# One place per head: values, transposes, scores and turns of neighbouring heads moved together in a two-block transformer kernel

## The chip, the core and the metric

The kernel runs on one core of one Trainium2 chip. The metric is device microseconds of one execution. The core has five engines that run on their own instruction streams and meet at semaphores: TensorE (PE in the rows; PEld is its weight loads), VectorE (DVE), ScalarE (ACT), GpSimd (POOL) and SyncE (SP), which here starts the weight transfers.

## What is computed

A sequence of 256 tokens with 2048 channels goes through a first block (four mixers and a feed-forward network) and then through two layers of a second block. The change touches only the attention part of these two layers:

```python
def second_block(x, ...):
    for l in range(DEPTH_2):                       # 2 layers
        h = rmsnorm_2(x, attn_norm[l])
        proj = h @ w_in[l]
        c_q, c_kv, k_rope, rq, rk, rv, rg = jnp.split(proj, split_pts, axis=-1)
        a = mla_attention(c_q, c_kv, k_rope, ...)   # 8 heads, softmax(q k^T) v, causal
        r = retention(rq, rk, rv, rg, cos, sin)     # 8 heads, (q k^T * decay) v, groupnorm, silu gate
        mixed = jnp.concatenate([rmsnorm_2(a, beta_attn[l]), r * beta_ret[l]], axis=-1)
        x = x + mixed @ w_o[l]
        h = rmsnorm_2(x, mlp_norm[l])
        x = x + jnp.square(jax.nn.relu(h @ w_up[l])) @ w_down[l]
    return rmsnorm_2(x, final_norm)
```

## The kernel before

**Panels.** Every large product streams its weights from HBM in panels. A panel of the attention part holds two k-tiles of 1024 columns (1 MB). ScalarE rounds it to the high part `whi` (L2058, two buffers, waits until TensorE has freed the buffer, `pan`), VectorE subtracts to get the low part `wlo` (L2979, `low(p)`), and TensorE multiplies in 24 matmuls of 128x512 (L1421): 16 with the high part, then 8 with the low part. The panels of a layer are numbered p = 0 to 63. The groups that matter are `rk` (24 to 31), `rv` (32 to 39), `rg` (40 to 47) and `o0` (48 to 55). The last panel of a group is ordered by output bank: (n0, r0), (n0, r1), (n1, r0), (n1, r1), six matmuls each. `rk`, `rv` and `rg` add into the same four PSUM banks, X, so the first matmuls of `rv` and `rg` wait until the group before has been copied out. Rows r0 go out on ScalarE (`rows_out`, L2065, semaphore `evA`), rows r1 on VectorE (L2990, `evD`), two copies of 128x512 each.

**Places.** The head work is small and is put between these matmuls. A panel has three places, `between(p, 0)`, `(p, 1)` and `(p, 2)`: in an ordinary panel after 8 matmuls, after 16 (before the low part), and after all 24; in the last panel of a group after 6, 18 and 24. Places are numbered q = 3 * (p - 24) + pos. The functions `mla_turn`, `ret_turn`, `mix_turn` and the offsets behind them say at which q each piece of each head is written, and all three engines that take part read the same functions:

- attention head m: scores on TensorE (L1313, L1315), masked and reduced on VectorE (L3044, L3047), exponential on ScalarE one place later (L2115), transposes of the probabilities on TensorE (L1324) and their copy on VectorE (L3054), values on TensorE (L1345 to L1347), normalised on VectorE (L3062);
- `mla_squares`, `mla_root` (L2142, a square root on ScalarE) and `mla_scaled` (L3103) follow the last attention head by fixed offsets;
- retention head h: transposes of query and key (L1293, L1294), copied out by ScalarE (`transposed`, L2108), with the decay matrix of that head computed by ScalarE right behind (`decays`, L2122, an exponential); scores (L1308, L1309), weighted on VectorE (L3041, L3042); values (again L1345 to L1347), moments on VectorE (L3068), copied out by ScalarE (`head_out`, L2127);
- `mix_turned(b)`: four transposes (L624) of the mixed activations.

All four are fp32 products or transposes. Each engine works in program order, so a piece that waits holds back everything behind it on its engine. The order inside one place is the order of the loops in `between` for TensorE and in the `slot(q)` of ScalarE and VectorE.

Of the kernel before, what the change touches and what calls it, by code (L numbers as in the profile page):

```python
# [186 lines left out]


def mla_turn(m):
    return 2 + 5 * m  # L190


def ret_turn(h):
    return 45 + 3 * h


def mix_turn(b):
    return 57 + 3 * b


MLA_SCORES, MLA_PROBS, MLA_VALUES = 2, 5, 7
RET_SCORES, RET_VALUES = 2, 4
LATENT_TURN, RET_MIX_TURN = (10, 2), (50, 2)
FFN_TURNS = {(60, 0): 0, (60, 2): 1, (61, 1): 2, (62, 0): 3}

# [40 lines left out]
def build(nc, A, out, place, n_const):  # L246
    with ExitStack() as ctx:
# [177 lines left out]
        def psum(bank, n=512, rows=P, at=0):  # L425
            return ps[0:rows, bank, at:at + n]
# [164 lines left out]
        def _(pe):  # L591
# [28 lines left out]
            def turn_tiles(tile, b, bank):  # L620

                for j in range(2):
                    for r in range(RT):
                        last = tr(psum(bank, P, at=SEQ * j + P * r), tile(2 * b + j, r), ident)  # L624
                last.then_inc(sig["tr"], 1)
# [9 lines left out]
            def turn_chunk(at, sums, n):  # L635

                pe.wait_ge(sig["resid"], sums["resid"] + n + 1)
                if n >= 2:
                    pe.wait_ge(sig["xt"], at["xt"] + 2 * n - 2)
                for b in (2 * n, 2 * n + 1):  # L640
                    turn_tiles(x_tile, b, 4 + b % 4)
# [16 lines left out]
            def up(norm_at, even=0, between=None, chunk=None):  # L658
# [6 lines left out]
                def group(Q, g4, bank, wait_tiles, first=False, between=None):  # L665
                    for u in range(4):
# [27 lines left out]
                        if first and chunk and u < 2:  # L694
                            chunk(u + 2)

                group(Q, at["upd"], even, False, first=True, between=between)
                group(Q + 1, at["upd"] + 4, odd, False)
                with pe.Fori(1, 8) as i:
# [553 lines left out]
            for layer in range(DEPTH2):  # L1253
# [14 lines left out]
                def evicted(name, r, n):  # L1268

                    ev = "evD" if r else "evA"  # L1270
                    pe.wait_ge(sig[ev], at[ev] + GROUP[name]["ev"] + n + 1)

                def rope_turns():
                    evicted("kv1", 0, 1)
                    evicted("kv1", 1, 1)
                    pe.wait_ge(sig["rope"], rope["rope"] + 1)
                    for j in range(HEADS2 // 2):
                        for r in range(RT):
                            tr(psum(Y + 3 - j // 2, P, at=SEQ * (j % 2) + r * P), qrope[:, r, j * P:(j + 1) * P], ident)
                    for r in range(RT):  # L1280
                        last = tr(psum(Y, P, DR, at=r * P), proj[:, r, C_KR:C_KR + DR], ident)
                    last.then_inc(sig["tT"], 1)

                def head_transposes(h):
                    if h:

                        pe.wait_ge(sig["evT"], heads["evT"] + h)
                    else:
                        pe.wait_ge(sig["rope"], rope["rope"] + 2)
                    for r in range(RT):  # L1290
                        q = proj[:, r, C_RQ + h * P:C_RQ + (h + 1) * P]
                        k = proj[:, r, C_RK + h * P:C_RK + (h + 1) * P]
                        tr(psum(Y, P, at=r * P), q, ident)  # L1293
                        last = tr(psum(Y, P, at=SEQ + r * P), k, ident)  # L1294
                    last.then_inc(sig["tT"], 1)
# [23 lines left out]
                def prob_transposes(m):  # L1319
                    pe.wait_ge(sig["pr"], heads["pr"] + m + 1)  # L1320
                    if m:
                        pe.wait_ge(sig["pt"], heads["pt"] + m)
                    for b in range(3):
                        last = tr(psum(Y + 2, P, at=b * P), prob[:, b * P:(b + 1) * P], ident)  # L1324
                    last.then_inc(sig["xp"], 1)

                def head_values(i):
                    h = i % 8
                    if i < 8:
                        pe.wait_ge(sig["pt"], heads["pt"] + i + 1)  # L1330
                        p = probT
                        v = [kv[:, r, h, DN:2 * DN] for r in range(RT)]
                    else:
                        pe.wait_ge(sig["dS"], heads["dS"] + i + 1)
                        p = soft[:, i % 2, :]
                        v = [proj[:, r, C_RV + h * P:C_RV + (h + 1) * P] for r in range(RT)]

                    if 1 <= i <= 8:
                        pe.wait_ge(sig["oq"], heads["oq"] + i)
                    if i == 8:  # L1340
                        evicted("rv", 0, 1)
                        evicted("rv", 1, 1)
                    if i > 8:
                        pe.wait_ge(sig["oo"], heads["oo"] + i - 8)
                    mm(psum(Y + 3, P), p[:, 0:P], v[0], start=True, stop=True)  # L1345
                    mm(psum(Y + 3, P, at=P), p[:, P:SEQ], v[0], start=True, stop=False)
                    mm(psum(Y + 3, P, at=P), p[:, SEQ:384], v[1], start=False, stop=True).then_inc(sig["vv"], 1)  # L1347

                def mix_turned(b):
                    if b == 0:  # L1350
                        pe.wait_ge(sig["mla"], mixed["mla"] + 1)
                        pe.wait_ge(sig["pt"], heads["pt"] + 8)
                    elif b < 4:
                        pe.wait_ge(sig["xt"], mixed["xt"] + b)
                    if b < 4:
                        turn_tiles(lambda k, r: qn[:, r, k, :], b, Y + 2)
                    else:
                        turn_tiles(lambda k, r: proj[:, r, C_RQ + (k - 8) * P:C_RQ + (k - 7) * P], b, X + b - 4)

                def latents():  # L1360

                    pe.wait_ge(sig["rsr"], lora["rsr"] + 1)
                    for n in range(3):
                        turn_tiles(lambda k, r: proj[:, r, k * P:(k + 1) * P], n, X + n)

                def between(p, pos):

                    q = 3 * (p - HEAD_PANEL) + pos
                    if (p, pos) == (0, 2) and layer:
                        pe.wait_ge(sig["resid"], add_o["resid"])  # L1370
                        for b in range(4, 8):
                            turn_tiles(x_tile, b, Y + b - 4)
                    if p in (1, 2) and pos == 2 and not layer:
                        turn_chunk(pre, sums, p + 1)
                    if (p, pos) == LATENT_TURN:
                        latents()
                    if q == mla_turn(0):
                        rope_turns()
                    for i in range(8):
                        if q == ret_turn(i):  # L1380
                            head_transposes(i)
                    for i in range(8):
                        if q == mla_turn(i) + MLA_SCORES:
                            head_scores(i)
                        if q == ret_turn(i) + RET_SCORES:
                            head_scores(8 + i)
                    for i in range(8):
                        if q == mla_turn(i) + MLA_PROBS:
                            prob_transposes(i)
                    for i in range(8):  # L1390
                        if q == mla_turn(i) + MLA_VALUES:
                            head_values(i)
                        if q == ret_turn(i) + RET_VALUES:
                            head_values(8 + i)
                    for b in range(4):
                        if q == mix_turn(b):
                            mix_turned(b)
                    if (p, pos) == RET_MIX_TURN:
                        pe.wait_ge(sig["ret"], mixed["ret"] + 1)
                        for r in range(RT):  # L1400
                            evicted("rg", r, 1)
                        for b in range(4, 8):
                            mix_turned(b)
                    if (p, pos) in FFN_TURNS:
                        b = FFN_TURNS[p, pos]
                        if b == 0:

                            pe.wait_ge(sig["resid"], add_o["resid"] + 2)
                        turn_tiles(x_tile, b, Y + b)
# [2043 lines left out]
```

## Time and profile before

| what | value |
|---|---|
| median of 3 runs | 3266.09 us (3265.69 to 3267.18) |
| the profiled execution | 3266.15 us |
| its span, first to last instruction | 3264.4 us |
| TensorE busy | 3239.4 us, 99% of the span |
| VectorE busy | 2141.8 us, 66% |
| ScalarE busy | 1554.7 us, 48% |
| chain that ended last | 96% TensorE |
| granted TensorE clock, mean | 0.999 |

The busy time of TensorE is modelled from pipelined matmuls, so it says that the engine was nearly always supplied, and not how well each matmul ran. The start of one instruction to the start of the next is the better measure of what a piece costs. The attention groups rk, rv and rg lie at 1231 to 1398 us in the first layer and at about 2300 to 2468 us in the second.

### The profile page before, as it was taken

What the parts mean: (1) busy time and instruction counts of PE and PEld (TensorE: products, weight loads), DVE (VectorE), ACT (ScalarE), POOL (GpSimd) and SP (SyncE); (2) the same over time, 40 slices, a digit from 0 to 9 for tenths busy, and PEclk for the clock granted to TensorE, in tenths of its full rate; (3) what the DMA queues carried; (4) which work ended last, traced back from release to release, by engine and by line L of the source; (5) the groups of instructions that cost most, each with busy time, mean ns of one, the idle gap of its engine ahead of it and who ended that gap; (6) DMA issues with size and microseconds to landing.
All of it is one profiled execution on the core that took longest, in us unless ns stands there. A gap on an engine that the chain in (4) does not pass through costs nothing.

```text
span 3264.4 us, 45496 instructions
## 1 busy us (share of the span) xinstructions
PE 3239.4 (99%) x17258; PEld 2795.1 (86%) x17258; DVE 2141.8 (66%) x2513; ACT 1554.7 (48%) x1815; POOL 267.5 (8%) x211
## 2 busy tenths in 40 slices
PE   8999999999999999999999999999999999999999
PEld 8999888888888888888888888888888888888887
DVE  8898665555555656555555688884656555568887
ACT  5345454344444544544434455554444544345555
POOL 6422000000000025000000000001410000000000
PEclk9999999999999999999999999999999999999999
DMA  7544565555555555455555565655545565556564
GB/s 212 166 130 156 192 206 181 193 191 185 193 193 193 171 169 182 147 186 180 181 193 192 182 205 194 201 180 173 186 144 179 193 193 186 187 186 200 194 204 155
DMA packets 249327, 598.65 MB, mean 183 GB/s; under 512 B 22296, under 2 KB 64248, under 8 KB 248184
## 3 DMA queue, kind: packets, MB, share of 16 engines
q1 hardware_dynamic: 248056, 591.17, 56.1%
q0 software_dynamic: 768, 5.24, 0.4%
q8 instruction: 83, 1.36, 0.2%
q10 hardware_dynamic: 384, 0.58, 0.0%
q14 instruction: 36, 0.29, 0.0%
HBM read 594.86 MB, written 2.10 MB: 183 GB/s over the span
## 4 chain that ended last, share of the span: by engine, by line
PE 96%; DVE 3%; ACT 1%; DVEq 0%; issue 0%; DMA 0%; SPq 0%; ACTq 0%
PE ps L1166 27%; PE ps L681 21%; PE ps L1421 18%; PE ps L687 11%; PE ps L1118 4%; PE ps L1069 3%; PE ps L755 2%; PE ps L763 2%; PE ps L756 2%; PE ps L1478 1%; PE ps L624 1%; PE ps L1473 1%; DVE wlo L2295 1%; PE ps L1315 0%; PE ps L1313 0%
## 5 line engine op out<-in xcount | busy, mean ns | idle before, releaser
L2295 DVE TENSOR_TENSOR wlo<-raw,whi 128x2048 fp32r<-128x2048 f32 (+1 forms) x425 | 973.2, 2290 | 587.9 <-ACT whi L1591 587.4
L1591 ACT CAST whi<-raw 128x2048 fp32r<-128x2048 f32 x425 | 805.7, 1896 | 495.1 <-PE ps L687 426.1
L681 PE MATMUL ps<-xT,whi 128*128 128x512 f32 x3072 | 733.6, 391 | 1.4 <-DVE xT L2313 1.1
L681 PEld LDWEIGHTS ps<-xT,whi 128*128 128x128 f32 x3072 | 564.6, 188 | 111.6 <-issue 1.3
L1166 PE MATMUL ps<-whi,stage 128*128 128x512 f32 x2592 | 619.8, 389 | 0.0
L1166 PEld LDWEIGHTS ps<-whi,stage 128*128 128x128 f32 x2592 | 486.2, 188 | 100.7
L1421 PE MATMUL ps<-whi,xT 128*128 128x512 f32 (+1 forms) x1792 | 444.1, 389 | 1.1 <-DVE wlo L2979 0.9
L687 PEld LDWEIGHTS ps<-xT,wlo 128*128 128x128 f32 x3072 | 393.9, 191 | 15.0
L687 PE MATMUL ps<-xT,wlo 128*128 128x256 f32 x3072 | 398.5, 283 | 0.0
L2979 DVE TENSOR_TENSOR wlo<-raw,whi 128x2048 fp32r<-128x2048 f32 (+3 forms) x126 | 276.0, 2191 | 170.5 <-ACT whi L2058 170.5
L1421 PEld LDWEIGHTS ps<-whi,xT 128*128 128x128 f32 x1792 | 326.2, 188 | 63.4 <-issue 1.7
L1986 ACT CAST stage<-big 128x256 fp32r (+3 forms) x384 | 134.1, 397 | 475.5 <-PE ps L1166 402.1
L2058 ACT CAST whi<-raw 128x2048 fp32r<-128x2048 f32 (+3 forms) x125 | 224.3, 1794 | 252.6 <-PE ps L1421 226.6
L1166 PE MATMUL ps<-wlo,stage 128*128 128x512 f32 x1296 | 326.0, 389 | 0.0
L1166 PEld LDWEIGHTS ps<-wlo,stage 128*128 128x128 f32 x1296 | 243.1, 188 | 51.2 <-DVE wlo L2295 0.8
L1421 PE MATMUL ps<-wlo,xT 128*128 128x512 f32 (+1 forms) x896 | 235.9, 388 | 0.0
L2872 DVE TENSOR_TENSOR stage<-big,stage 128x256 fp32r<-128x256 f32 (+1 forms) x384 | 146.3, 418 | 86.7 <-ACT stage L1986 86.2
L1421 PEld LDWEIGHTS ps<-wlo,xT 128*128 128x128 f32 x896 | 164.4, 188 | 31.5
L1650 ACT COPY up_lo<-ps 128x256 f32<-128x256 f32 x192 | 71.5, 373 | 171.8 <-PE ps L687 106.3
L755 PE MATMUL ps<-xT,whi 128*128 128x272 f32 x560 | 145.6, 294 | 1.4 <-issue 1.4
L756 PE MATMUL ps<-xT,whi 128*128 128x272 f32 x560 | 142.2, 287 | 0.0
L755 PEld LDWEIGHTS ps<-xT,whi 128*128 128x128 f32 x560 | 105.2, 188 | 6.3 <-issue 6.0
(489 smaller groups left out, 2874.2 us busy)
## 6 DMA issues: line engine op xcount, KB each, us to landing
raw<-in_mlp_w SPq DMA_DIRECT2D x128, 1024.0 KB, 5.1
raw<-in_w_up SPq DMA_DIRECT2D x128, 1024.0 KB, 5.2
raw<-in_w_down SPq DMA_DIRECT2D x128, 1024.0 KB, 5.3
raw<-in_w_in SPq DMA_DIRECT2D x100, 1024.0 KB, 5.1
raw<-in_w_o SPq DMA_DIRECT2D x32, 1024.0 KB, 5.3
raw<-in_w_out SPq DMA_DIRECT2D x16, 1024.0 KB, 5.1
raw<-in_w_in SPq DMA_DIRECT2D x16, 832.0 KB, 4.4
raw<-in_w_uq SPq DMA_DIRECT2D x8, 768.0 KB, 4.3
```

The source lines that it names most:

```text
L681: mm(psum(bank + j), whi[:, u % 2, c:c + P], xT[:, k, :], start=k == 0, stop=False)
L687: last = mm(psum(bank + j, SEQ), wlo[:, u % 2, c:c + P], xT[:, k, 0:SEQ], start=False, stop=k == KD - 1)
L755: mm(psum(j, L), hi, xT1[:, k, 0, :], start=k == 0, stop=False)
L756: mm(psum(j, L), hi, xT1[:, k, 1, :], start=False, stop=False)
L1166: return mm(psum(bank + 2 * r + n), x_of(kk, part, r), w[:, u % 2, c:c + 512], start=begin and kk == part == 0 and w is whi, stop=stop)
L1421: return mm(psum(bank + n_of * r + n, widths[n]), x_of(ks * i + kk, part, r), w[:, s, c:c + widths[n]], start=begin and kk == part == 0 an ...
L1591: act.copy(whi[:, u % 2, 0:width], raw[:, u, 0:width]).then_inc(sig["hi"], 1)
L1986: act.copy(stage[:, (2 * u + kk) % 4, 0:n], hT[:, bass.ds(k0 + kk, 1), 0:n].rearrange("p o n -> p (o n)"))\
L2058: act.copy(whi[:, p % 2, 0:panel_width(p)], raw[:, p % 4, 0:panel_width(p)]).then_inc(sig["hi"], 1)
L2295: tt(wlo[:, u % 2, 0:width], raw[:, u, 0:width], whi[:, u % 2, 0:width].bitcast(F32), SUB).then_inc(sig["lo"], 1)
L2872: tt(stage[:, k, SEQ:SEQ + n], hT[:, bass.ds(k0 + kk, 1), 0:n].rearrange("p o n -> p (o n)"), stage[:, k, 0:n].bitcast(F32), SUB).then_inc ...
L2979: tt(wlo[:, p % 2, 0:w], raw[:, p % 4, 0:w], whi[:, p % 2, 0:w].bitcast(F32), SUB).then_inc(sig["lo"], 1)
```

## The change

Only the numbers that place the heads and the order of the pieces inside one place of TensorE are different. No instruction is added or taken away.

```diff
 def mla_turn(m):
-    return 2 + 5 * m
+    return 2 + 4 * m
 def ret_turn(h):
-    return 45 + 3 * h
+    return 43 + 3 * h
 def mix_turn(b):
-    return 57 + 3 * b
+    return 58 + 3 * b
-MLA_SCORES, MLA_PROBS, MLA_VALUES = 2, 5, 7
-RET_SCORES, RET_VALUES = 2, 4
+MLA_SCORES, MLA_PROBS, MLA_VALUES = 2, 6, 10
+RET_SCORES, RET_VALUES = 3, 6
...
                     for i in range(8):
-                        if q == ret_turn(i):
-                            head_transposes(i)
+                        if q == mla_turn(i) + MLA_VALUES:
+                            head_values(i)
+                        if q == ret_turn(i) + RET_VALUES:
+                            head_values(8 + i)
+                    for i in range(8):
+                        if q == mla_turn(i) + MLA_PROBS:
+                            prob_transposes(i)
                     for i in range(8):
                         if q == mla_turn(i) + MLA_SCORES:
                             head_scores(i)
                         if q == ret_turn(i) + RET_SCORES:
                             head_scores(8 + i)
                     for i in range(8):
-                        if q == mla_turn(i) + MLA_PROBS:
-                            prob_transposes(i)
-                    for i in range(8):
-                        if q == mla_turn(i) + MLA_VALUES:
-                            head_values(i)
-                        if q == ret_turn(i) + RET_VALUES:
-                            head_values(8 + i)
+                        if q == ret_turn(i):
+                            head_transposes(i)
```

Before, attention head m has its scores at q = 4 + 5m, its transposes at 7 + 5m and its values at 9 + 5m, together with the scores of head m + 1. Now scores stand at 4 + 4m, transposes at 8 + 4m and values at 12 + 4m: one place holds the values of head m, the transposes of m + 1 and the scores of m + 2. Before, retention head h has three places of its own in each panel (45 + 3h, 47 + 3h, 49 + 3h); now the values of h, the scores of h + 1 and the transposes of h + 2 stand at 49 + 3h, which is position 1 of a panel.

TensorE, retention heads, first before (one head's three pieces in panels 40 and 41, between runs of panel matmuls):

```order
L1293 MATMUL ps<-cst,big 128x128 [waits evT]
L1294 MATMUL ps<-cst,big 128x128
L1293 MATMUL ps<-cst,big 128x128
L1294 MATMUL ps<-cst,big 128x128
L1421 MATMUL ps<-whi,xT 128x512 x8
L1345 MATMUL ps<-big 128x128 [waits evA,evD,oq,dS]
L1346 MATMUL ps<-big 128x128
L1347 MATMUL ps<-big 128x128
L1421 MATMUL ps<-wlo,xT 128x512 [waits lo]
L1421 MATMUL ps<-wlo,xT 128x512 x7
L1308 MATMUL ps<-big 128x256 [waits dS,evT]
L1309 MATMUL ps<-big 128x128
```

and of the change, panel 40:

```order
L1345 MATMUL ps<-big 128x128 [waits evA,evD,oq,dS]
L1346 MATMUL ps<-big 128x128
L1347 MATMUL ps<-big 128x128
L1308 MATMUL ps<-big 128x256 [waits dS,evT]
L1309 MATMUL ps<-big 128x128
L1293 MATMUL ps<-cst,big 128x128 [waits evT]
L1294 MATMUL ps<-cst,big 128x128
L1293 MATMUL ps<-cst,big 128x128
L1294 MATMUL ps<-cst,big 128x128
L1421 MATMUL ps<-wlo,xT 128x512 [waits lo]
L1421 MATMUL ps<-wlo,xT 128x512 x7
```

The three pieces now follow each other, without panel matmuls between them.

TensorE at the end of panel 39, the last of `rv`, and the beginning of `rg`. Before, the scores of the first retention head stand behind the last six matmuls:

```order
L1421 MATMUL ps<-whi,xT 128x512 x2
L1421 MATMUL ps<-wlo,xT 128x512
L1421 MATMUL ps<-whi,xT 128x512 x2
L1421 MATMUL ps<-wlo,xT 128x512
L1308 MATMUL ps<-big 128x256 [waits dS,evT]
L1309 MATMUL ps<-big 128x128
L1421 MATMUL ps<-whi,xT 128x512 [waits evA,hi]
L1421 MATMUL ps<-whi,xT 128x512 [waits evA]
```

and of the change:

```order
L1308 MATMUL ps<-big 128x256 [waits dS,evT]
L1309 MATMUL ps<-big 128x128
L1293 MATMUL ps<-cst,big 128x128 [waits evT]
L1294 MATMUL ps<-cst,big 128x128
L1293 MATMUL ps<-cst,big 128x128
L1294 MATMUL ps<-cst,big 128x128
L1421 MATMUL ps<-whi,xT 128x512 x2
L1421 MATMUL ps<-wlo,xT 128x512
L1421 MATMUL ps<-whi,xT 128x512 x2
L1421 MATMUL ps<-wlo,xT 128x512
L1421 MATMUL ps<-whi,xT 128x512 [waits evA,hi]
L1421 MATMUL ps<-whi,xT 128x512 [waits evA]
```

The scores of head 0 and the transposes of head 1 stand six matmuls ahead of the end, and nothing stands between the end of `rv` and the first matmul of `rg`.

ScalarE in panels 39 and 40, before (the row `L2065 ... x2` is `rows_out` of `rv`):

```order
L2058 CAST whi<-raw 128x2048 [waits pan,raw0]
L2108 COPY big<-ps 128x512 [waits tT]
L2122 ACTIVATE small<-cst 128x256
L2137 ACTIVATE up_lo,small<-big 128x128 [waits mls,oq]
L2137 ACTIVATE up_lo,small<-big 128x128
L2065 ACTIVATE big<-ps,rs 128x512 [waits done] x2
L2058 CAST whi<-raw 128x2048 [waits pan,raw1]
```

and of the change, from the end of panel 38:

```order
L2108 COPY big<-ps 128x512 [waits tT]
L2122 ACTIVATE small<-cst 128x256
L2142 ACT_TABLE_LOAD
L2142 ACTIVATE rs<-ss,cst 128x2 [waits msum]
L2058 CAST whi<-raw 128x2048 [waits pan,raw0]
L2108 COPY big<-ps 128x512 [waits sc,tT]
L2122 ACT_TABLE_LOAD
L2122 ACTIVATE small<-cst 128x256
L2065 ACTIVATE big<-ps,rs 128x512 [waits done] x2
L2058 CAST whi<-raw 128x2048 [waits pan,raw1]
```

What stands ahead of `rows_out` in panel 39 is now the copy of the second head's transposes, a table load and the decay of the second head; the square root with its own table load has moved from panel 40 to panel 38. The second layer has the same rows again.

## Rows read from the trace of the kernel before

**Rows 1.** The page: span; busy time, share and instructions of each engine.
```profile
span 3264.4 us, 45496 instructions
PE 3239.4 (99%) x17258; PEld 2795.1 (86%) x17258; DVE 2141.8 (66%) x2513; ACT 1554.7 (48%) x1815; POOL 267.5 (8%) x211
```

**Rows 2.** Waits of TensorE over the whole span: us in total, times, longest.
```profile
PE ps L1421 <- DVE wlo L2979: 0.9, 2, 0.5
```

**Rows 3.** Timeline of TensorE, attention heads: start, duration, line, operation, count.
```profile
1241.26 0.38 PE L1313 MATMUL ps<-big 128*128 128x128 f32 x2
...
1244.42 3.80 PE L1421 MATMUL ps<-whi,xT 128*128 128x512 f32 x16
...
1252.05 0.38 PE L1313 MATMUL ps<-big 128*128 128x128 f32 x2
...
1255.86 1.98 PE L1421 MATMUL ps<-wlo,xT 128*128 128x512 f32 x8
1257.67 1.98 PE L1421 MATMUL ps<-whi,xT 128*128 128x512 f32 x8
1259.49 0.49 PE L1324 MATMUL ps<-cst,big 128*128 128x128 f32 x3
...
1261.66 1.98 PE L1421 MATMUL ps<-wlo,xT 128*128 128x512 f32 x8
```

**Rows 4.** The same view, retention head in panels 41 and 42.
```profile
1353.25 0.59 PE L1308 MATMUL ps<-big 128*128 128x256 f32 x2
...
1355.76 0.27 PE L1293 MATMUL ps<-cst,big 128*128 128x128 f32 x1
...
1358.04 0.38 PE L1345 MATMUL ps<-big 128*128 128x128 f32 x2
...
1360.56 0.59 PE L1308 MATMUL ps<-big 128*128 128x256 f32 x2
```

**Rows 5.** Timeline of TensorE, last panels of rk (31) and rv (39).
```profile
1278.71 0.62 PE L1421 MATMUL ps<-whi,xT 128*128 128x512 f32 x2
...
1282.80 0.49 PE L1324 MATMUL ps<-cst,big 128*128 128x128 f32 x3
...
1334.42 0.27 PE L1294 MATMUL ps<-cst,big 128*128 128x128 f32 x1
...
1339.22 2.09 PE L1421 MATMUL ps<-whi,xT 128*128 128x512 f32 x8
```

**Rows 6.** Timeline of ScalarE in panel 39.
```profile
1334.73 0.59 ACT L2108 COPY big<-ps 128x512 f32<-128x512 f32 x1 [0.53 <-PE ps L1294]
1335.21 0.42 ACT L2122 ACTIVATE small<-cst 128x256 f32<-128x256 f32 x1
1335.53 0.30 ACT L2137 ACTIVATE up_lo<-big 128x128 f32<-128x128 f32 x1
...
1337.48 0.69 ACT L2065 ACTIVATE big<-ps,rs 128x512 f32<-128x512 f32 x1 [0.69 <-PE ps L1421]
```

**Rows 7.** Timeline of ScalarE in panel 41, with a table load.
```profile
1349.08 0.59 ACT L2108 COPY big<-ps 128x512 f32<-128x512 f32 x1 [0.97 <-PE ps L1294]
1349.68 1.28 ACT L2122 ACT_TABLE_LOAD   x1
1350.98 0.42 ACT L2122 ACTIVATE small<-cst 128x256 f32<-128x256 f32 x1
```

**Rows 8.** The same view at the end of rg: both copies of rows_out together.
```profile
1397.96 1.27 ACT L2065 ACTIVATE big<-ps,rs 128x512 f32<-128x512 f32 x2
```

**Rows 9.** Timelines of VectorE and TensorE at panel 63: a wait that ends.
```profile
1481.88 2.28 DVE L2979 TENSOR_TENSOR wlo<-raw,whi 128x2048 fp32r<-128x2048 f32 x1
...
1484.31 0.70 PE L1421 MATMUL ps<-whi,xT 128*128 128x512 f32 x2 [0.46 <-DVE wlo L2979]
1484.85 0.39 PE L1421 MATMUL ps<-wlo,xT 128*128 128x512 f32 x1
```

**Rows 10.** Timeline of VectorE: `mla_scaled` in panel 40.
```profile
1345.26 1.42 DVE L3103 TENSOR_SCALAR big<-big,rs 128x1024 f32<-128x1024 f32 x2
```

## Prediction

> **What bounds the kernel now.** First the page: TensorE is busy for 3239.4 of 3264.4 us, the other engines for two thirds of the span and less [rows 1]. Next the waits of TensorE: of the line of all attention panels, L1421, the table has one row, 0.9 us in 2 waits [rows 2]. One of these is at 1484.31 us, in panel 63 [rows 9]; the other is its like in the second layer. So in the panels that the change touches (24 to 47) TensorE never waits, and time can only come or go in two ways: each island of small matmuls may cost more or less than its own matmuls, or an edge may begin to wait. I looked for the first in the starts on TensorE, and for the second by laying the new order of ScalarE and VectorE against the places where TensorE needs them.
>
> **What an island costs.** Eight panel matmuls take 1.81 us from start to start (1255.86 to 1257.67), and whatever lies between such blocks is the cost of the island. Attention, scores alone: 1241.26 to 1244.42 with eight matmuls, 3.16 - 1.81 = 1.35 us. Transposes alone: 1259.49 to 1261.66, 2.17 - 1.81 = 0.36. Scores and values together: 1252.05 to 1255.86, 3.81 - 1.81 = 2.00 [rows 3]. In retention each piece has eight panel matmuls behind it: scores 2.51 - 1.81 = 0.70 us, transposes 2.28 - 1.81 = 0.47, values 2.52 - 1.81 = 0.71 [rows 4]. The values are the same six matmuls in both kinds of heads. Apart, attention scores and values would be 1.35 + 0.71 = 2.06; together they are 2.00. Taking away one island is thus worth 0.06 us here, and that is rounded.
>
> **Islands removed.** Per layer, before: attention 17 (eight transposes, one scores alone, seven of scores with values, one values alone), retention 24. After: attention 10 (q = 4, 8, ... 40), retention 10 (q = 43, 46, ... 70). The turns of mix stand in a retention island before and after. That is 21 fewer, 42 in both layers. Bounds per island: 0 (one matmul after another costs what it costs, and the switch is free) and 0.06. The one direct pair gives 0.06, but a pair of larger numbers rounded to 0.01 carries it; I take 0.04: 42 x 0.04 = 1.7 us gained, between 0 and 2.5.
>
> **Slack of the heads.** Between scores and transposes of an attention head lie now four places where there were three, between transposes and values four where there were two; in retention three where there were two. Everything an island waits for was started one island earlier, a third of a panel to more than a panel before. In retention the chain behind the island is: copy of the transposes, decay, copy of the head, on ScalarE [rows 6] 0.59 + 0.42 us and a smaller copy, and it ends about when the eight low matmuls (1.81 us) end. The next rounding of weights can't begin earlier than that anyway, and TensorE needs it a whole panel later. I cost this at nothing; if that cover were gone, each late island would cost what it is late by (third rival).
>
> **The end of rv.** Here I expect a new wait. `rg` writes the banks of `rv`, so its first matmul waits for the first copy of `rows_out` on ScalarE, its second for the second. Before, ScalarE does these copies early: the first has ended and the second starts at 1337.48, and `rg` starts at 1339.22 [rows 5, 6]. After, three things stand ahead of them in program order: the copy of head 1's transposes, which TensorE emits only after 18 of the panel's 24 matmuls; a table load, since the square root of `mla_root` now comes just before and the decay is an exponential; and the decay. Count from the start of panel 39:
> - 18 panel matmuls 4.10 us (1278.71 to 1282.80 in the like panel 31) [rows 5]. Then the scores of head 0 and the transposes of head 1, 0.70 + 0.47 = 1.17 less what one joint saves. The last of the four transposes starts about two thirds into their 0.47, at 4.10 + 0.66 + 0.32 = 5.08, and the nominal start of `rg` is 3 x 1.81 + 1.13 = 6.56.
> - ScalarE picks the copy up 0.31 us after the start of the last transpose (1334.42 to 1334.73) [rows 5, 6]: 5.39. The table load follows the start of the copy by 0.60, the exponential follows the load by 1.30 (1349.08, 1349.68, 1350.98) [rows 7]: it starts at 7.29. The next activation follows 0.32 later (1335.21 to 1335.53) [rows 6]: the first copy of `rows_out` starts at 7.61.
> - One copy is 0.69 us, two in a row end after 1.27 [rows 6, 8]: they end at 8.30 and 8.88.
> - TensorE starts 0.15 us after a releaser ends (1481.88 + 2.28 = 1484.16, start 1484.31), and two matmuls later it is 0.54 on, of which the first took about 0.3 [rows 9]. So `rg` starts at 8.45, its second matmul at 9.03 and its third at 9.33, where 6.56 + 2 x 0.23 = 7.02 was nominal.
>
> The loss is 2.3 us per layer, 4.6 in both. From below: without the table load all is 1.3 earlier, and 1.0 per layer is lost, 2.0 in both. VectorE has moved work there too: `mla_scaled`, 1.42 us [rows 10], stands before the low part of panel 40 and head 0's weighting, but its own copies are only needed after four more matmuls. It would have its last copy done near 7.5 us, TensorE asks for it near 9.9; with ScalarE's delay gone it would be asked for at 6.56 + 5 x 0.23 = 7.7. Nothing is added for it. The ends of `rk` and `rg` keep their order: no island stands before the copies of `rk` on ScalarE, except the exponential of an attention head, which by the same kind of count ends before the middle of the panel, and at q = 70 stand the same values as before.
>
> **Sum.** Against the profiled execution's own 3266.15 us, of which 3264.4 are the span: 3266.15 - 1.7 + 4.6 = 3269.05, say 3269.0. The profiled execution lies 0.06 us above the median of the runs, so the same number holds for it. That is 0.09% slower, and a measurement of this kernel can hardly tell less than 0.2% (6.5 us) from no change.
>
> **A rule weighed.** The exponential starts 1.30 us after the table load starts, with nothing between [rows 7]. The Trainium skill, page "ScalarE: Activation LUTs", section "What ACT_TABLE_LOAD costs", counts about 1283 ns for the load and about 1380 ns more for a drain at every switch of the set. The trace agrees on the load and shows no drain in this kernel. By the rows the new wait is 2.3 us per layer, by the page it would be near 3.7.
>
> **Rivals.**
> 1. The copies of `rv` don't get late, or the load hides in the time in which ScalarE waits for the transposes. For it: before, ScalarE idles 0.53 us ahead of such a copy [rows 6], and there is no wait at all today. Against it: the load stands behind the copy in the new order of ScalarE. Only the islands' gain is left: 3266.15 - 1.7 = 3264.4. Chance 0.12.
> 2. A switch of tables holds ScalarE for longer than the load when activations are queued close behind it: the engine must first empty. Priced with one more load's time, 1.28 to 1.38 us per layer: 4.6 + 2.7 - 1.7 = 5.6, 3271.8. Against it speaks the 1.30 of the row [rows 7]. Chance 0.05. (This is the drain that the Trainium skill describes in the section named above.)
> 3. Slower beyond doubt: the joined islands wait. Up to three pieces now ask for results of VectorE and ScalarE at one place, and TensorE has no panel matmuls between them to bridge a late one. The forecast has 40 such places in both layers; from 3.6 / 40 = 0.09 us of wait at each the kernel is over 0.2% slower, and at 0.3 us it is 3269.0 + 12 = 3281. For it: VectorE is one queue, and an island at position 0 of a panel puts its head work ahead of the low part of the next. Against it: that low part is only needed after sixteen matmuls of the next panel, and today's islands of scores and values, nearly as large, show no wait [rows 2]. Chance 0.07.
> 4. Faster by over 0.2%: the islands would have to give (6.5 + 4.6) / 42 = 0.26 us each, and an island of transposes costs only 0.36 with its three matmuls [rows 3]; or 0.16 with no new wait. Chance 0.02.
>
> **How the numbers follow.** The forecast has 0.74, with a range of its own of 3267.9 to 3270.5 (the gain from 2.5 to 0, the loss from 4.3 to 4.9). The bound of a load that costs nothing gives 3266.15 + 2.0 - 1.7 = 3266.5 and lies inside the wider range. Rivals 1 and 2 reach to 3264.4 and 3271.8; with them 0.91 of the chance is held, without the first too little. So the range is 3264.2 to 3272.0. Within 0.2%: 0.74 + 0.12 + 0.05, less a little for what lies at the edge, 0.90. Slower 0.08, faster 0.02.
>
> **What would show it.** In the waits of TensorE: a row L1421 behind ScalarE's L2065, close to 3.6 us in 2 to 4 times, longest about 1.7 (idle counts from the modelled end of the matmul before). In ScalarE's timeline of panel 39: copy L2108, table load, exponential, two L2065, without gaps. On TensorE, one island per ordinary retention panel that costs about 1.8 us, 0.70 + 0.47 + 0.71 less two joints, where three islands cost 1.88. If instead L1313, L1324, L1345 or L1308 appear in the waits, rival 3 has begun; if the start of `rg` shows no gap, rival 1. The prediction is wrong if the total moves by more than 6 us either way, or if a wait lies at other ends of groups.

## The result

The changed kernel takes 3270.52 us (median of 22 runs, 3268.8 to 3273.14), the kernel before 3266.11 us (22 runs, 3265.61 to 3267.18): 4.4 us or 0.14% longer, ratio 1.0014 (95% interval 1.0008 to 1.0019). That is within 0.2%, as forecast; the forecast time was 3269.0 us. The interval leaves out 1, so the small loss itself is clear of noise, more than the prediction had expected of such a measurement. One thing wasn't forecast: the runs of the changed kernel spread over 4.3 us, those of before over 1.6 us.

The page of the changed kernel, span and busy times, against [rows 1]:

```profile
span 3267.0 us, 45496 instructions
PE 3239.3 (99%) x17258; PEld 2796.7 (86%) x17258; DVE 2144.7 (66%) x2513; ACT 1553.5 (48%) x1815; POOL 266.7 (8%) x211
```

TensorE is busy for as long as before (3239.3 us against 3239.4), and the span has grown by 2.6 us: time in which it stood. The waits of TensorE, against [rows 2]:

```profile
PE ps L1421 <- ACT big L2065: 3.4, 2, 1.7
...
PE ps L1421 <- DVE wlo L2979: 0.9, 2, 0.5
```

The second row is the old one. The first is new: two waits of 1.7 us for ScalarE's `rows_out`. ScalarE's timeline of panels 38 and 39, against [rows 6, 7]:

```profile
1330.80 0.59 ACT L2108 COPY big<-ps 128x512 f32<-128x512 f32 x1 [1.52 <-PE ps L1294]
...
1331.72 1.28 ACT L2142 ACT_TABLE_LOAD   x1
...
1337.84 0.58 ACT L2108 COPY big<-ps 128x512 f32<-128x512 f32 x1 [2.72 <-PE ps L1294]
1338.44 1.28 ACT L2122 ACT_TABLE_LOAD   x1
1339.74 0.42 ACT L2122 ACTIVATE small<-cst 128x256 f32<-128x256 f32 x1
1340.06 1.25 ACT L2065 ACTIVATE big<-ps,rs 128x512 f32<-128x512 f32 x2
```

ScalarE first idles 2.72 us for the transposes of head 1 and then does copy, table load, decay and the two copies of rv without a gap. TensorE at the same place, against [rows 5]:

```profile
1336.55 0.59 PE L1308 MATMUL ps<-big 128*128 128x256 f32 x2
...
1337.53 0.27 PE L1294 MATMUL ps<-cst,big 128*128 128x128 f32 x1
...
1338.80 0.40 PE L1421 MATMUL ps<-wlo,xT 128*128 128x512 f32 x1
1340.87 4.18 PE L1421 MATMUL ps<-whi,xT 128*128 128x512 f32 x16 [1.68 <-ACT big L2065]
```

The last matmul of rv starts at 1338.80 and the first of rg 2.07 us later, where 0.23 would be usual: 1.84 us lost. The sixteen matmuls of rg in the last row take 4.18 us, where they take 3.82 in e2 below, which has no wait; the second of them waits for ScalarE's second copy. Together that is the 2.2 us by which the experiments below measure the wait. A joined retention island, against [rows 4]:

```profile
1344.89 0.38 PE L1345 MATMUL ps<-big 128*128 128x128 f32 x2
...
1348.49 3.79 PE L1421 MATMUL ps<-whi,xT 128*128 128x512 f32 x16
```

Island and eight matmuls take 3.60 us, so the island costs 3.60 - 1.81 = 1.79 us, where the three islands cost 1.88.

**A measure free of the rest of the program.** Everything that the change touches lies between two marks on TensorE: the transposes of the attention queries (L1279, place 2) and the transposes of the finished retention heads (L624, panel 50). In the timeline of TensorE they stand, for both layers, before:

```profile
1236.52 1.04 PE L1279 MATMUL ps<-cst,big 128*128 128x128 f32 x8
...
1414.71 1.91 PE L624 MATMUL ps<-cst,big 128*128 128x128 f32 x16
...
2306.05 1.03 PE L1279 MATMUL ps<-cst,big 128*128 128x128 f32 x8
...
2484.26 1.91 PE L624 MATMUL ps<-cst,big 128*128 128x128 f32 x16
```

and with the change:

```profile
1235.83 1.03 PE L1279 MATMUL ps<-cst,big 128*128 128x128 f32 x8
...
1415.67 1.91 PE L624 MATMUL ps<-cst,big 128*128 128x128 f32 x16
...
2307.06 1.03 PE L1279 MATMUL ps<-cst,big 128*128 128x128 f32 x8
...
2486.91 1.91 PE L624 MATMUL ps<-cst,big 128*128 128x128 f32 x16
```

That is 178.2 us per layer before and 179.85 after, 3.3 us for both. I call this stretch the segment. The median rose by 1.1 us more than the segments of this profile, so something was still missing. Outside the two segments nothing moves with the change: over all thirteen profiles of this document the rest of the span is 2907.3 to 2908.6 us, 2908.0 before and 2907.3 in the change's first profile.

### The profile page after: what moved, and what is told of

The parts are those of the page before. It is cut to its first block, busy times and chain, and to the rows that moved or that the text cites. A ratio compares the mean times of both kernels' runs of the same rounds, so it can differ in the third digit from the quotient of the medians.

```text
span 3267.0 us, 45496 instructions
## 1 busy us (share of the span) xinstructions
PE 3239.3 (99%) x17258; PEld 2796.7 (86%) x17258; DVE 2144.7 (66%) x2513; ACT 1553.5 (48%) x1815; POOL 266.7 (8%) x211
## 4 chain that ended last, share of the span: by engine, by line
PE 96%; DVE 3%; ACT 1%; DVEq 0%; issue 0%; DMA 0%; SPq 0%; ACTq 0%
PE ps L1166 27%; PE ps L681 21%; PE ps L1421 18%; PE ps L687 11%; PE ps L1118 4%; PE ps L1069 3%; PE ps L763 2%; PE ps L755 2%; PE ps L756 2%; PE ps L1478 1%; PE ps L624 1%; PE ps L1473 1%; DVE wlo L2295 1%; PE ps L1313 0%; PE ps L1315 0%
## 5 line engine op out<-in xcount | busy, mean ns | idle before, releaser
L1421 PE MATMUL ps<-whi,xT 128*128 128x512 f32 (+1 forms) x1792 | 438.1, 387 | 4.5 <-ACT big L2065 3.4
L1421 PEld LDWEIGHTS ps<-whi,xT 128*128 128x128 f32 x1792 | 329.9, 188 | 71.0 <-issue 5.9
L1421 PE MATMUL ps<-wlo,xT 128*128 128x512 f32 (+1 forms) x896 | 236.2, 388 | 0.0
L1421 PEld LDWEIGHTS ps<-wlo,xT 128*128 128x128 f32 x896 | 164.7, 188 | 31.7
```

The source lines that it names most:

```text
L1421: return mm(psum(bank + n_of * r + n, widths[n]), x_of(ks * i + kk, part, r), w[:, s, c:c + widths[n]], start=begin and kk == part == 0 an ...
```

## The experiments

Each has 11 runs where nothing else is said. Medians of before beside them: 3266.07 us for e1 to e4, 3266.31 for e5 to e8, 3266.40 for e9.

**e1, e10 and e11: the changed kernel again**, no edit, for more profiles.

> The changed kernel, nothing else. It gives a second profile. Between the turns of attention (L1279) and the turns of retention (L624 in panel 50) each layer took 178.2 us before and 179.85 after, so +3.3 us in both layers; the median moved by 4.4 and the runs spread over 4.3 us where those of before spread over 1.6. Theory 'clock': the rest of the median and the spread are short stretches at the lower granted clock, which some executions have and others not; then a second profile that is slower than the first shows more time at half clock, and the segment between the two marks is 179.85 where there is none. Theory 'drift': the rest lies somewhere in the arrival of data, at an unchanged clock. Expected median 3270.5, 3269.8 to 3271.5.

> The changed kernel again, for one more profile. e7 showed in one layer 3.4 us at half clock right behind a wait of 1.85 us, and that layer was 1.5 us longer than the other. If the change has the same, a profile of it at 3270.4 us or more has such a stretch behind the wait at the start of rg in one layer and a segment of 181.4 there; one at 3269 to 3270 has none and 179.85 in both.

> As e10: one more profile of the changed kernel, with the same two outcomes.

e1: median 3269.88 us (3269.17 to 3271.79), segments 179.82 and 179.84, its profiled execution 3269.78 us. By its own test e1 doesn't speak for the theory 'clock': this execution is 1.0 us slower than the first one profiled, and yet its segments are the same and the clock stays at 1.00 in them; the 1.0 us lies ahead of the first mark (1236.89 against 1235.83). e10, 3271.45 us: segments 179.84 and 181.43. e11, 3272.59 us: segments 181.45 and 181.40. That is the outcome that was expected of an execution over 3270.4 us, in e11 in both layers. The marks of e10's second layer:

```profile
2308.07 1.03 PE L1279 MATMUL ps<-cst,big 128*128 128x128 f32 x8
...
2489.50 1.91 PE L624 MATMUL ps<-cst,big 128*128 128x128 f32 x16
```

The stretches of TensorE just around the start of rg (the third column from the right is the granted clock), first in the change's first profile, then e10, then e11, layer one and layer two each:

```profile
1340.00:1350.00 10.00, 9.11 (x45) 7.60 (x46) 3.56 (x7) 5.52 (x8) 0.00 (x0) 1.00 0.50 178
2412.00:2422.00 10.00, 9.88 (x49) 8.20 (x50) 3.64 (x8) 5.40 (x6) 0.00 (x0) 1.00 0.43 150
```

```profile
1337.00:1347.00 10.00, 8.31 (x42) 6.58 (x41) 5.75 (x6) 5.24 (x6) 0.00 (x0) 1.00 0.32 105
...
2410.00:2420.00 10.00, 8.30 (x32) 6.33 (x32) 3.92 (x5) 5.23 (x6) 0.00 (x0) 0.83 0.44 130
```

```profile
1337.00:1347.00 10.00, 8.30 (x32) 6.29 (x31) 5.37 (x6) 5.23 (x6) 0.00 (x0) 0.83 0.31 105
...
2410.00:2420.00 10.00, 8.30 (x32) 6.36 (x31) 5.16 (x6) 5.23 (x6) 0.00 (x0) 0.83 0.33 107
```

Where the clock is 0.83 in a stretch of 10 us, it was at the lower of its two levels (1.2 GHz) for 3.4 us of it (10 x 0.17 / 0.5), only 32 matmuls started instead of 42 (first two rows of e10), and just that layer's segment is 1.6 us longer. The wait in front is 1.68 us in all of them. So the same wait is followed by a slower stretch in some executions and not in others: in the four profiles of the change in 3 of 8. Three eighths of 1.6 us for each of two waits are 1.2 us on average. The first 22 runs have 1.1 us to spare by their median and 1.3 by their mean, the 11 of e1 only 0.5 and 0.9; four profiles are too few to hold the two against each other more closely.

**e2: ScalarE's copies of rv ahead of the place's work**, the rest as changed.

```diff
+                        early = name == "rv" and end and pos == 1
+                        if early:
+                            rows_out(name, proj[:, 0, C_RV:C_RG], X, rs[:, R_ATTN:R_ATTN + 1])
                         if HEAD_PANEL <= p < OUT_PANEL:
                             slot(3 * (p - HEAD_PANEL) + pos)
...
-                            if name == "rv":
-                                rows_out(name, proj[:, 0, C_RV:C_RG], X, rs[:, R_ATTN:R_ATTN + 1])
```

> The changed kernel, with ScalarE's two copies of rv's output in panel 39 ahead of the work of that place (copy of head 1's transposes, table load, decay). Theory 'late copies': the wait at the start of rg is all that the change costs, so it vanishes in both layers, each segment is 2.3 us shorter than after (177.5), and the time is 3266.1 - 1.3 = 3264.8 if the rest and the spread come with the wait. Rival 'islands': the joined islands themselves bring the lower clock; then the wait is gone and the runs still spread over 3 us or more, with a median near 3266. Rival 'another wait takes its place' (VectorE's own copies, which come after moved work there): segment above 178.

Median 3265.08 us (3264.5 to 3265.78), ratio 0.9997 (0.9988 to 1.0006). The marks of the first layer:

```profile
1236.55 1.04 PE L1279 MATMUL ps<-cst,big 128*128 128x128 f32 x8
...
1414.17 1.91 PE L624 MATMUL ps<-cst,big 128*128 128x128 f32 x16
```

The segment is 177.62, and 177.64 in the second layer: 0.56 us per layer under before, 2.2 under the change. The waits have no row of L1421 behind L2065 any more. The two segments give -1.1 us, the median -1.0, and the runs spread over 1.3 us: the joined islands themselves bring no spread. Against before the interval of the medians contains 1; it is the segments that tell the two kernels apart.

**e3: only the late copies**, in the kernel before. The results of the added exponentials aren't used.

```diff
                             if name == "rv":
+                                for _ in range(9):
+                                    fn(decay[:, 1, :], const("rel"), ACT.Exp, scale=LOG_GAMMA[1])
+                                    act.drain()
                                 rows_out(name, proj[:, 0, C_RV:C_RG], X, ...)
```

> The kernel before, with nine more exponentials (each drained) on ScalarE ahead of the copies of rv in panel 39, so that the copies come some 4 to 5 us later and TensorE has to wait for them by 1.5 to 3 us in each layer; all islands stand as before. What the exponentials write is not used. Theory 'late copies': +3 to +6 us by the segments, and if the wait itself brings the lower clock, the runs spread as the changed kernel's do (4 us). Rival 'islands': the median rises by exactly what the segments show and the runs spread over under 2 us.

Median 3272.01 us (3270.6 to 3273.23). Its waits:

```profile
PE ps L1421 <- ACT big L2065: 3.7, 2, 1.9
```

The segments are 180.57 and 180.60 (marks at 1236.22 and 1416.79, 2308.13 and 2488.73), +4.8 us in both; the clock of this profile, its lowest run, doesn't fall there. The median is 5.9 over before and the spread 2.6 us, with all islands as before. So the excess over the segments (1.2 us) and a wider spread come with the wait and without the joined islands; the spread had been expected at 4 us, as in the change. That the clock makes this excess too was not seen, since no other execution of e3 was profiled.

**e4: square root and scaling four places later**, the rest as changed, so that no table load stands ahead of rv's copies.

```diff
-                    if q == mla_turn(7) + MLA_VALUES + 4:
+                    if q == mla_turn(7) + MLA_VALUES + 8:
                         mla_root()
...
-                    if q == mla_turn(7) + MLA_VALUES + 5:
+                    if q == mla_turn(7) + MLA_VALUES + 9:
                         mla_scaled()
```

> The changed kernel with mla_root and mla_scaled four places later (q = 48 and 49, where they were before), so that the two table loads lie in panels 40 and 41 again; the copy of head 1's transposes and its decay still stand ahead of the copies of rv. Theory 'late copies': the wait shrinks from 2.3 us by the 1.3 of the load to 1.0 per layer, segment 178.5, time about 2.6 us under the changed kernel: 3267.5 to 3268. If the load were hidden in waiting, the wait would stay at 2.3.

Median 3266.49 us (3266.06 to 3268.26). Its waits:

```profile
PE ps L1421 <- ACT big L2065: 0.5, 2, 0.3
```

Segment 178.41 in both layers, against e2's 177.63 without a wait: the wait costs 0.8 us per layer instead of 2.2. The table load is 1.4 of it: from the start of the copy of the transposes to the exponential ScalarE takes 1.90 us in the change (1337.84 to 1339.74) and 0.48 in e4. The median came out 1.0 below the 3267.5 that was expected at least, though the segment came as expected (178.5). It agrees with the segments: +0.4 us by both.

**e5 and e6: one kind of head joined, the other as before.**

```diff
 # e5, against the change
-    return 43 + 3 * h          # ret_turn
+    return 45 + 3 * h
-    return 58 + 3 * b          # mix_turn
+    return 57 + 3 * b
-RET_SCORES, RET_VALUES = 3, 6
+RET_SCORES, RET_VALUES = 2, 4
 # e6, against the change
-    return 2 + 4 * m           # mla_turn
+    return 2 + 5 * m
-MLA_SCORES, MLA_PROBS, MLA_VALUES = 2, 6, 10
+MLA_SCORES, MLA_PROBS, MLA_VALUES = 2, 5, 7
```

> The changed kernel with the retention heads and the turns of mix where they were before; only the attention heads are joined (10 islands instead of 17 per layer). The square root of mla_root lies in panel 38, and head 0's transposes, table load and decay come after 6 of panel 39's 24 matmuls, so the copies of rv should be done about 1 us before rg asks. Theory 'late copies': no wait, and 7 islands fewer give 0.2 us per layer: segment 178.0, median 3265.7, spread under 2 us.

> The changed kernel with the attention heads where they were before; only the retention heads are joined (10 islands instead of 24 per layer). Ahead of rv's copies on ScalarE stand the copy of head 1's transposes, its decay and the last mla_squares (0.6 us), but no table load. Theory 'late copies': TensorE waits for about 1.5 us per layer and gets 0.4 back from the islands: segment 179.3, median near 3268.5 with the part of the spread that waits bring.

e5: median 3265.65 us (3265.54 to 3266.68), no wait at rg, segment 178.12 in both layers. Seven islands fewer gave 0.08 us per layer. The median is 0.66 under before where the two segments give 0.16; so medians and segments can differ by half a microsecond with no wait at all. e6: median 3268.45 us (3267.64 to 3268.79), segments 179.17 and 179.12. Its waits:

```profile
PE ps L1421 <- ACT big L2065: 1.7, 2, 0.8
```

Less e5's share, retention alone would be at 178.2 - 0.5 = 177.7 without a wait (e2 less e5: 0.49 us for 14 islands and the new order among them), so its wait costs 1.45 us per layer; 1.5 was expected.

**e7 and e8: more waits, and a long one**, in the kernel before, with the same kind of delay as e3: nine exponentials also ahead of the copies of rk (e7), or twenty ahead of those of rv (e8).

> The kernel before with nine drained exponentials ahead of the copies of rv and nine more ahead of those of rk: two waits in each layer instead of one. e3 gained 4.8 us by its segments and 5.9 by its median. Theory 'each wait costs more than it lasts, by chance': the excess of the median over the segments doubles to about 2.4 us and the spread grows past 3 us. Rival 'the excess comes once, whatever the waits': it stays near 1.2 us.

> As e3 with twenty exponentials instead of nine, so TensorE waits for about 7 us at the start of rg in each layer. Theory 'clock': a wait of this length leads to a stretch at half clock behind it, visible in the granted clock of the panels of rg, and the segment grows by more than the wait. If the clock stays at 1.00 right behind a wait of 7 us, then the shorter waits of the change hardly lower it either, and the excess of the medians has another cause. By the waits alone: segment 178.2 + 7.6 = 185.8, time 3281.

e7: median 3277.53 us (3276.78 to 3277.91, 6 runs). Waits of 1.29 us at rv and 1.85 at rg in each layer. The stretches behind the two waits, first layer and second:

```profile
1286.00:1300.00 14.00, 13.37 (x64) 11.09 (x65) 7.30 (x10) 6.54 (x12) 12.45 (x8) 1.00 0.38 138
1343.00:1357.00 14.00, 13.18 (x68) 10.95 (x69) 7.92 (x13) 10.10 (x13) 0.00 (x0) 1.00 0.29 90
2360.00:2374.00 14.00, 13.59 (x65) 11.28 (x66) 7.44 (x9) 6.33 (x12) 12.66 (x8) 1.00 0.37 131
2417.00:2431.00 14.00, 13.42 (x59) 10.94 (x60) 7.42 (x11) 9.23 (x11) 0.00 (x0) 0.88 0.23 79
```

Only behind the last is the clock below full, and the second layer's segment is 183.96 against 182.43: 1.5 us. The median is 11.2 over before, the segments without a fallen clock give 8.5: the excess is 2.8, where 2.4 was expected for twice the waits. The spread, 1.1 us, did not grow, against the expectation of over 3. An excess of 2.8 would need nearly two such stretches in an ordinary execution; the profile, of the fastest of the six, shows one. So that each wait is followed by the lower clock by a chance of its own isn't shown by e7.

e8: median 3285.66 us (3284.44 to 3286.11, 5 runs), wait 7.17 us in each layer:

```profile
1340.00:1356.00 16.00, 9.45 (x34) 7.65 (x35) 3.80 (x9) 10.82 (x20) 0.00 (x0) 0.68 0.24 82
1356.00:1372.00 16.00, 16.00 (x85) 13.53 (x84) 8.56 (x18) 8.77 (x10) 0.00 (x0) 1.00 0.38 126
2420.00:2436.00 16.00, 9.54 (x39) 7.82 (x39) 4.39 (x9) 11.06 (x21) 0.00 (x0) 0.79 0.23 83
```

Here the clock has fallen in both layers, for 10 and 7 us of these stretches, part of them in the wait itself, and the segments are 188.5 and 187.9 where the wait alone gives 185.9 (178.2 + 7.17, and the 0.5 by which e3's segments grew beyond its idle time).

**e9: e2 with the old order inside a place** (transposes of retention, scores, transposes of probabilities, values): the four loops of `between` swapped back.

> e2 (copies of rv first, no wait) with the order inside a place as before: transposes of retention, scores, transposes of probabilities, values. Only the joining of the islands is left of the change. Theory 'joining alone gives the gain': as e2, segment 177.6 and median 3265.1. Rival 'the order matters': values ahead of the rest save VectorE's waits or small pauses on TensorE; then the segment is longer than 177.6 by more than 0.1, or waits of L1345 or L1324 appear.

Median 3265.21 us (3264.77 to 3266.03), segments 177.79 and 177.77, no new wait. The marks of its first layer:

```profile
1236.38 1.04 PE L1279 MATMUL ps<-cst,big 128*128 128x128 f32 x8
...
1414.17 1.91 PE L624 MATMUL ps<-cst,big 128*128 128x128 f32 x16
```

That is 0.15 us per layer more than in e2, over the bound of 0.1 that was set for the rival 'the order matters', while the four segments of the change without a fallen clock in its first profile and e1 lie within 0.03 of each other. So of the 0.57 us that e2 gains per layer under before, the joining gives 0.42 and the new order the last 0.15. The medians of e2 and e9 can't be told apart. Why the order matters was not looked into.

**All of them beside each other.** Medians and segments (both layers together) less those of before, in us; for e7 the segments are counted without the fallen clock:

| run | wait at rg, idle time | median | segments | median less segments | spread |
|---|---|---|---|---|---|
| change | 1.68 | +4.4 | +3.3 | 1.1 | 4.3 |
| e1 (the same kernel) | 1.68 | +3.8 | +3.3 | 0.5 | 2.6 |
| e3 | 1.85 | +5.9 | +4.8 | 1.2 | 2.6 |
| e7 | 1.85 and 1.29 at rv | +11.2 | +8.5 | 2.8 | 1.1 |
| e6 | 0.85 | +2.1 | +1.9 | 0.2 | 1.2 |
| e4 | 0.3 | +0.4 | +0.4 | 0.0 | 2.2 |
| e2 | none | -1.0 | -1.1 | 0.1 | 1.3 |
| e5 | none | -0.7 | -0.2 | -0.5 | 1.1 |
| e9 | none | -1.2 | -0.8 | -0.4 | 1.3 |

An excess of 1.1 us and more stands only beside waits of 1.68 us and more; one of 0.5, as in e1, is no more than the difference without a wait.

## Why the prediction was right, and what it lacked

- **Where the time goes.** As forecast: one new wait, at the start of rg, in each layer, behind ScalarE's copies of rv. TensorE's idle time was forecast at 3.6 us in all and is 3.4; the longest is 1.7 as forecast.
- **Its size.** Forecast 2.3 us per layer. e2 takes the wait away by moving two copies and nothing else, and gains 2.2. e4 confirms that the table load is over half of it; without the load I had forecast 1.0 and it is 0.8. The mechanism was right step by step, and not only the number.
- **The rule weighed.** ScalarE's exponential starts 1.30 us after the load in the change as well (1338.44, 1339.74), with nothing between. By what the Trainium skill states on its page "ScalarE: Activation LUTs", section "What ACT_TABLE_LOAD costs", the wait would have been near 3.7 us; the trace says 2.2. Rival 2 is out.
- **The islands.** Forecast a gain of 1.7 us for 42 of them, measured 1.1 (e2, by the segments), inside the bounds of 0 and 2.5. By e9 0.8 of it is the joining, 0.02 us for each of 42 islands where I had taken 0.04, and 0.3 is the order inside a place, which the prediction had not priced at all. Attention with the new order gives 0.01 us per island (e5), retention 0.035. So the one pair of attention that I had worked from (0.06) isn't borne out. Of the terms that stand in the sum this is the one that was mis-sized by most.
- **The sum.** With the two measured terms: 3266.1 + 4.4 - 1.1 = 3269.4. The median is 3270.5. What the sum lacked is the clock: after the wait TensorE's clock falls to its lower level for 3.4 us in some executions, at 1.6 us each. I had priced the wait by its length alone, so this term stood at nothing, and it is the largest miss. e10 and e11 show the stretches in the changed kernel itself, e3 shows that the wait without the islands is enough for excess and a wider spread, and e2 that the islands without the wait bring neither. That these stretches make up the whole 1.1 us is an estimate from four profiles.
- **The margin.** The median lies at the upper end of the narrower range of 3267.9 to 3270.5. That end was added up wrongly: with a gain of 0 and a loss of 4.9 it is 3271.1. The smaller gain of the islands and the missing clock term both pushed upwards, so nothing cancelled by luck; the forecast held since both are small beside 0.2%.
- **Rivals.** 1 (no wait) fell by the first profile. 3 (waits at every place) fell too: between the marks TensorE has no wait but the one at rg, and L1345, L1324, L1313 and L1308 stand in no row. 4 (islands that give 0.16 us each or more) fell by e2's 1.1 us for all 42.
- **What stays open.** e4 has waits of 0.3 us only, and yet 3 of its 11 runs lie 0.9 to 1.7 us above the highest of the others. No profile caught one. What decides in which execution the clock falls wasn't found out. The spread has a part outside the segments as well: seven of the thirteen profiles (the change's four, e5, e6 and e7) have one or two stretches of 3.4 us at the lower clock already within the first 35 us of the program (a granted clock of 0.83 at 20 to 30 us in the change's first profile, 1.00 in that of before), and the first mark lies anywhere from 1235.83 to 1237.14 us. This is ahead of everything changed; e5, with such a stretch and no wait at rg, has a spread of 1.1 us, so it doesn't explain the 4.3.

## What to carry to other kernels

When pieces are moved on one engine, lay the other engines' program order against the places where the busy engine needs them: here the transposes of a head were moved close to the end of a product and a square root in front of an exponential, so a late copy, a table load and the exponential came to stand ahead of the copies that free the banks of the next product. That cost 4.4 us, four times the gain of 1.1, and the table load was over half of it (e4). A copy that frees the bound engine's next buffer belongs ahead of work that can wait (e2, 4.8 us under the changed kernel timed beside it, e1). A short wait of a busy TensorE can cost more than it lasts (1.6 us more in three of the eight cases of the changed kernel), and a spread that grows with a change can be a hint of it, though e7 shows an excess without the spread.

## What the runs showed of the hardware

- A wait of 1.68 us in an otherwise full stream of matmuls was followed by 3.4 us at half clock in 3 of 8 cases, at 1.6 us each; waits of 1.85 us in 1 of 4 (e3, e7), of 1.29 us in 0 of 2 (e7), of 0.85 us in 0 of 2 (e6), of 7.17 us in 2 of 2 (e8, for 7 to 10 us, which began in the wait).
- Separate islands of small fp32 products between the panel matmuls cost next to nothing beyond their own length: joining them saved 0.02 us for each island fewer (e9: 0.84 us for 42), and the order inside a place another 0.15 us per layer (e2 against e9).
- A table load between a copy and an exponential on ScalarE took 1.28 us, and it put the exponential 1.4 us later (1.90 us behind the start of the copy in the change, 0.48 in e4).
